# Key compression of a hybrid decoder layer: gathered rows packed by position in the block instead of by block

### What does this kernel compute?

```python
CMP_BLOCK = 32
HEAD_DIM = 128

def compress(rows, pos_emb, w):
    B, L, G, dh = rows.shape
    nb = L // CMP_BLOCK
    blocks = rows[:, :nb * CMP_BLOCK].reshape(B, nb, CMP_BLOCK, G, dh) + pos_emb[None, None, :, None, :]
    return jnp.einsum('bnlgd,lde->bnge', blocks, w)

def nsa_branch(q, q_pos, kc, vc, ks, vs, kw, vw, kw_pos, gates, p):
    ...
    ck = compress(kc, p['cmp_pos_k'], p['cmp_w_k'])
    cv = compress(vc, p['cmp_pos_v'], p['cmp_w_v'])
    ...
```

### What does the change do?

`kc` holds the same values in another order: before, the 32 positions of one block lie side by side, so the columns of one product are 32 elements apart; after, the columns of one product lie side by side, and the positions of one block are COLS elements (273 or 16) apart. The copies into `kc` (ScalarE for the prompt's own rows, VectorE for the pages and the position embedding) write with that stride, and a page's copy is split in two, one for each head.

```diff
--- before.py
+++ after.py
@@ -922,7 +922,7 @@
     with ExitStack() as es:
         sb = lambda name, shape, dt=F32: es.enter_context(sbuf(nc, f"{tag}_{name}", shape, dt))
         sem = lambda name: new_sem(nc, es, f"{tag}_{name}")
-        kc = sb("kc", [P, COLS * CMP]) if room is None else room[:, 0:COLS * CMP]
+        kc = sb("kc", [P, COLS * CMP])[:, :] if room is None else room[:, 0:COLS * CMP]
         page = sb("page", [P, PAGES, NG * P]) if nb else None
         wt = sb("w", [P, 2, LC, P])
         posn = sb("pos", [CMP, P])
@@ -935,6 +935,7 @@
         w_loaded = [sem(f"w_loaded{i}") for i in range(2)]
         block = es.enter_context(stage_block(nc))
         bias = n.cbias[:, m:m + 1]
+        by_column = kc.rearrange("p (l c) -> p c l", l=CMP)
         spread = nb * PAGES
         split = 0.6 if nb else 0.1
         page_at = lambda u: split * u / (spread + 1)
@@ -973,13 +974,12 @@
                     last.then_inc(turned, 1)
             yield split
             pe.wait_ge(gathered, 1 + (1 if own else 0))
-            kv = kc[:, :].rearrange("p (c l) -> p c l", l=CMP)
             for l in range(CMP):
                 i = l // LC
                 if l % LC == 0:
                     yield chunk_at(i)
                     pe.wait_ge(w_loaded[i % 2], 16 * (i // 2 + 1))
-                last = nc.tensor.matmul(ps[:, 0:COLS], wt[:, i % 2, l % LC, :], kv[:, :, l], start=(l == 0), stop=(l == CMP - 1))
+                last = nc.tensor.matmul(ps[:, 0:COLS], wt[:, i % 2, l % LC, :], kc[:, l * COLS:(l + 1) * COLS], start=(l == 0), stop=(l == CMP - 1))
                 if l % LC == LC - 1:
                     last.then_inc(w_used, 1)
 
@@ -993,7 +993,8 @@
             load_weights(0)
             load_weights(1)
             if own:
-                nc.scalar.copy(kc[:, 0:nown * CMP].rearrange("p (g t) -> p g t", g=NG), Z[:, 2 * m:2 * m + 2, 0:G.s0]).then_inc(gathered, 1)
+                nc.scalar.copy(by_column[:, 0:nown, :].rearrange("p (g c) l -> p g c l", g=NG),
+                               Z[:, 2 * m:2 * m + 2, 0:G.s0].rearrange("p g (c l) -> p g c l", l=CMP)).then_inc(gathered, 1)
             yield from load_pages(act, range(1, PAGES, 2))
             for i in range(2, CMP // LC):
                 yield chunk_at(i - 1.5)
@@ -1003,18 +1004,21 @@
         @block.vector
         def _(dve):
             for i in range(nb):
-                at = (nown + i * SB) * CMP
+                at = nown + i * SB
                 for pg in range(PAGES):
                     u = i * PAGES + pg
                     yield page_at(u + 0.5)
                     dve.wait_ge(turned, u + 1)
-                    nc.vector.tensor_copy(kc[:, at:at + NG * PAST].rearrange("p (g t) -> p g t", g=NG)[:, :, pg * P:(pg + 1) * P],
-                                          ps_t[:, u % 2, 0:NG * P].rearrange("p (g t) -> p g t", g=NG)).then_inc(saved, 1)
+                    for g in range(NG):
+                        c = at + g * NCMP + pg * (P // CMP)
+                        last = nc.vector.tensor_copy(by_column[:, c:c + P // CMP, :],
+                                                     ps_t[:, u % 2, g * P:(g + 1) * P].rearrange("p (c l) -> p c l", l=CMP))
+                    last.then_inc(saved, 1)
                     G.bg(pace * (u % 2))
             yield split
             if first:
                 dve.wait_ge(pos_turned, 1)
-                nc.vector.tensor_copy(kc[:, (COLS - 1) * CMP:COLS * CMP], ps_p[:, 0:CMP])
+                nc.vector.tensor_copy(by_column[:, COLS - 1, :], ps_p[:, 0:CMP])
             dve.drain().then_inc(gathered, 1)
             G.bg(4 * pace)
             yield 1.0
```

### What did one profiled run look like?

One profiled execution on the slowest core, in us unless ns is written; L12 is line 12 of the kernel. 1 busy time (PEld: TensorE's weight loads), 2 busy tenths in 40 slices (PEclk: granted clock), 3 DMA queues, 4 the chain that ended last, 5 costly groups with the idle time before them and its releaser, 6 DMA issues. The chain is left out here.

```text
span 5264.2 us, 42420 instructions
## 1 busy us (share of the span) xinstructions
PE 4065.3 (77%) x16480; PEld 3059.3 (58%) x16480; DVE 2697.2 (51%) x3961; ACT 438.1 (8%) x1011; POOL 1299.6 (25%) x790
## 2 busy tenths in 40 slices
PE   7798998899987878789768879873111499999962
PEld 6677886668876767667556667662111344444420
DVE  1121022131016977436648416657999866665576
ACT  1011010021001001201002200000000100000000
POOL 0000000000000344323434203414556222222246
PEclk9899999979998969879869859986555799999986
DMA  4433434423545989878878639966888699999998
GB/s 145 150 120 122 144 127 144 132 67 112 175 139 180 337 310 354 320 276 331 328 270 311 224 93 394 399 271 244 313 316 345 268 407 414 397 411 421 420 415 373
DMA packets 386426, 1410.64 MB, mean 268 GB/s; under 512 B 41938, under 2 KB 94914, under 8 KB 264386
## 3 DMA queue, kind: packets, MB, share of 16 engines
q0 software_dynamic: 113184, 824.23, 39.0%
q1 hardware_dynamic: 239650, 560.52, 29.8%
q10 hardware_dynamic: 33392, 23.19, 1.4%
HBM read 1380.32 MB, written 31.70 MB: 268 GB/s over the span
## 5 line engine op out<-in xcount | busy, mean ns | idle before, releaser
L2211 POOL DMA_INDIRECT ring<-in_peer_u,eid x256 | 478.3, 1868 | 2464.1 <-DVE gate L2297 1678.5
L2044 PE MATMUL m_ps<-hT,W 128*128 128x256 f32 (+1 forms) x3072 | 775.7, 410 | 57.0 <-DVEq L1018 18.5
L2044 PEld LDWEIGHTS m_ps<-hT,W 128*128 128x128 f32 x3072 | 618.8, 205 | 174.3 <-issue 30.2
L2216 DVE SCALAR_TENSOR_TENSOR ring<-ring,h 128x2048 f32<-128x2048 f32 x256 | 578.8, 2288 | 214.0 <-DMA ring<-in_peer_u,ex_eid 213.3
L2216 DVE SCALAR_TENSOR_TENSOR ring<-ring,hx 128x2048 f32<-128x2048 f32 x256 | 576.9, 2287 | 95.9 <-DMA ring<-in_peer_u,eid 57.3
L2211 POOL DMA_INDIRECT ring<-in_peer_u,ex_eid x256 | 392.9, 1535 | 608.3 <-DVE ring L2216 567.1
L2221 DVE SCALAR_TENSOR_TENSOR ex_s<-ring,ex_dots,ex_s 128x2048 f32<-128x2048 f32 x128 | 301.0, 2351 | 161.0 <-DMA ring<-in_peer_v,ex_eid 154.9
L2477 PE MATMUL ex_ps<-ex_right,ex_left 128*128 128x128 f32 x512 | 107.1, 376 | 352.8 <-DVE ex_left L2581 350.0
L2211 POOL DMA_INDIRECT ring<-in_peer_v,eid x128 | 219.5, 1715 | 549.8 <-DVE hx L2221 519.3
L537 PE MATMUL pr_ps<-hT,W 128*128 128x256 f32 (+1 forms) x1536 | 342.2, 386 | 4.3 <-DVEq L214 4.3
L2221 DVE SCALAR_TENSOR_TENSOR hx<-ring,dots,hx 128x2048 f32<-128x2048 f32 x128 | 301.0, 2352 | 69.1 <-DMA ring<-in_peer_v,eid 63.4
(11 more groups left out here) (519 smaller groups left out, 5394.8 us busy)
## 6 DMA issues: line engine op xcount, KB each, us to landing
W<-in_w_in SPq DMA_DIRECT2D x200, 1024.0 KB, 5.3
W<-in_w_branch SPq DMA_DIRECT2D x48, 1024.0 KB, 5.3
W<-in_w_out SPq DMA_DIRECT2D x32, 1024.0 KB, 6.4
ex_v<-in_peer_v SPq DMA_DIRECT2D x32, 1024.0 KB
hx<-in_peer_v SPq DMA_DIRECT2D x32, 1024.0 KB, 9.3
qT<-in_peer_v SPq DMA_DIRECT2D x32, 1024.0 KB, 9.1
h<-in_peer_v SPq DMA_DIRECT2D x32, 1024.0 KB, 9.4
W<-in_w_mem_kv SPq DMA_DIRECT2D x16, 1024.0 KB, 5.1
```

The source lines that it names most:

```text
L2044: last = nc.tensor.matmul(ps[:, b, 0:C], n.W.slot(unit)[:, k, b * P:(b + 1) * P], rows[:, k0 + k, 0:C], start=(first and k == 0), stop=(fi ...
L2211: nc.gpsimd.indirect_dma_start(pick.row, None, table, bass.IndirectOffsetOnAxis(ids, 0)).then_inc(pick.landed[0], 16)
L2216: nc.vector.scalar_tensor_tensor(pick.row, pick.row, 1.0, h, ALU.mult, ALU.mult, accum_out=out).then_inc(pick.used[0], 1)
```

### How fast was the old version?

| what | value |
|---|---|
| time, median of 3 runs | 5266.88 us (5251.06 to 5274.18) |
| the profiled execution | 5265.99 us, span 5264.2 us |
| PE busy | 4065.3 us (77%) |
| DVE busy | 2697.2 us (51%) |
| POOL busy | 1299.6 us (25%) |
| ACT busy | 438.1 us (8%) |
| DMA, mean over the span | 268 GB/s |

### What happened to the run time?

Run time stayed within half a per cent, down by 0.48%.

| | before | after |
|---|---|---|
| time, median of 10 runs each | 5252.94 us (5242.11 to 5274.18) | 5229.32 us (5220.36 to 5242.78) |
| ratio | | 0.9952, 95% interval 0.9940 to 0.9964 |
| the profiled execution | 5265.99 us, span 5264.2 us | 5220.67 us, span 5218.9 us |
| PE / DVE / ACT busy | 4065.3 / 2697.2 / 438.1 us | 4010.0 / 2705.6 / 439.8 us |

The change is worth 0.48% (0.36 to 0.60%), some 25 us (19 to 32) by the ratio; the medians are 23.6 us apart.

The account below looks back on a forecast made before the run. The prediction took TensorE to bound the first group's compression, busy for all 47.00 us of both stretches. From 5266.88 it took 29.0 us, with nothing from the second group: 5238, little lost behind, so 5239 us, range 5222 to 5262.

Parts of the forecast that it names:

- The size of the saving: First group's key and value compression beside the third merge: contiguous 273-column reads save TensorE 16 x 1.81 = 29.0 us.
- The weights: Weight loads in the first group's compression should keep up, having most of a chunk and the merge's products to land in.
- The extra copies: Page copies into kc: 64 more VectorE copies, at 422 ns each 27 us in total, fitting into 98.8 us idle.
- The feared other side: Strided half copies at 1.2 us, 154 us for all, make VectorE set the pages' pace: about 5278 us; slower 0.05.
- The second group: Second token group's 16-column products wait for weights by DMA, 30.2 us before the keys' alone, so give back nothing.
- How far the lead carries: Everything behind the compression, expert gathers at the end too, should start earlier by the 29.0 us, with little lost.
- The level: Starting time of the whole kernel, 5266.88 us, less 29.0 gives 5238; forecast 5239 us.
- faster and unchanged: Whole kernel's outcome, just past the half per cent bound: faster 0.52, same 0.43, slower 0.05.

### Why the prediction held, and where it was off

The main cause of the outcome is the distance between the columns that TensorE reads. With 32 elements between them, the 32 products of a series, and the merge's products between them, took 46.0 us of TensorE's time from the first weight load to the last; side by side they take 31.8 us. That is 14.2 us for keys and 14.2 us for values, 28.4 us, on an engine that was busy without a gap and at full granted clock in both stretches, before and after.

- **The size of the saving.** The prediction priced a contiguous column by the merge's products of 256 contiguous columns that run between the strided ones: 1.74 us for eight records, so 1.86 for 273 columns, against 3.67. (What it calls eight products are eight records, the four products of one chunk of weights; its sum counts by chunks and stands.) Measured was 1.85. The forecast of 29.0 us for both series became 29.1 by that pace (16 chunks, 1.82 us each), and 28.4 from first to last weight load, which leaves out the end of each series. That the stride does it, and no other part of the change, is shown: with the copies split but the order kept, the kernel took the time of before (ratio 1.0001, 0.9987 to 1.0014), and with the keys alone changed it got 16 us faster (8 to 24), with the keys' series at 31.8 us and the values' still at 46.0.
- **The weights.** They were expected to keep up with the faster chunks. They did: the first group's products show 0.0 us of idle time before them.
- **The extra copies.** 27 us more of VectorE work was given as what they add, to be hidden. They added 9.8 us (35.5 instead of 25.7): a half copy takes 371 ns with its strided write, not the 422 assumed, and neighbouring halves overlap (64 of 371 ns would be 23.7 us, and each group of 64 is busy for 17.8 at most). VectorE still waited 88.8 us for TensorE's transposes before these copies, and from the end of the keys' products to the start of the values' passed 67.7 us before and after (68 to 74 in the single executions of the four other kernels), so in the changed kernel none of it shows. The feared other side, strided writes of 1.2 us each that set the pace, did not come: 371 ns is 1.3 times the 284 ns of a half copy written side by side. Nor does the price of that side follow from its own figures: 154 us of copies are 128 more than the 25.7 of before and 29 more than the idle 98.8 could hide, which eats the saving; the further 10 us have no figure behind them.
- **The second group.** Its 16-column products were expected to give back nothing, since they wait for their weights. They waited 31.4 us before the keys' alone, where they had waited 30.2.
- **How far the lead carries.** It was 28.6 us right behind the compression, 29.5 if counted from the start of the keys' series, so the whole saving is there. At a point 1130 us later it was 27.4, but that is no proof: with the keys alone changed the lead there was 25.5 us in one execution, and with the copies split alone 3.7. At the end, the ratio gives 25 us (19 to 32). Whether a few of the 29 us are lost on the way can't be told from these runs: the interval holds both. In the one profiled pair the spans differ by 45.3 us, and 14.4 of them come from a later stretch of equal work that took 137.8 us at 0.81 of the clock instead of 152.2 at 0.74. Whether a shorter stretch there comes with the earlier start or by chance stays open.
- **The level.** The 5239 us counted down from 5266.88, the median of three runs. Ten runs of the kernel before have a median of 5252.94, so the step that was off is the starting point, by 14 us. The measured 5229.32 is 10 us below the forecast and inside the range. It is luck that the two misses partly cancel: the level 14 us too high, and the gain between the medians 4 us smaller than forecast (23.6 against 27.9). By the ratio the gain fell just short of the half per cent that the forecast put it past (0.48%, 0.36 to 0.60, against 0.53%), where faster and unchanged had been called nearly even.

Which distance costs was not part of the forecast. With columns 2 elements (8 bytes) apart a series took 32.4 us, with 4 elements (16 bytes) apart 47.4 us. So it is not the stride as such that halves the pace: it falls somewhere between 8 and 16 bytes from column to column. That fits a rule by which two neighbouring columns have to share 16 bytes; a plain bound on the distance would give the same two times, and no run tells them apart. Why 4 elements cost 1.4 us more than 32 is not shown either. The Trainium skill's page "SBUF — State Buffer" (the note on cachelines, section "Door 1: The DMA port swizzle") states that the memory has lines of 16 bytes and that at least two hits on a line are needed for full bandwidth; the two series agree with that. The same note puts the free distance for fp32 at 4 elements; measured, 4 elements cost all of it and 2 next to nothing, and the measurement decides.

### What carries over to other kernels?

Compare the start times of a float32 product's series with those of a contiguous one of the same stage: here 3.67 us for eight records against 1.74 gave the gain of TensorE's path within 1 us. Where a float32 matmul reads columns 4 or 32 elements apart, the two distances that cost here, and TensorE is the busy engine, move the stride to the copies that fill the tile, if their engine idles there (371 ns instead of 284 for each half page, on a VectorE that had 98.8 us to spare). Take the starting level from as many runs as the gain needs: a gain of half a per cent drowns in three runs that spread by 23 us.

### What did the runs show of the hardware that was not expected?

- Float32 columns 2 elements apart cost TensorE 0.6 us of a series of 31.8; 4 elements apart cost 15.6 us, and 32 elements 14.2, a little less than 4.
- A ScalarE copy of 128x512 from one SBUF tile to another took 618 ns when it wrote side by side and 1068 ns when it wrote with a stride of 273 elements, as its groups in the kernel before and in the changed one show:

```profile
L996 ACT COPY ring<-Zkv 128x512 f32<-128x512 f32 x2 | 1.2, 618 | 25.3 <-issue 25.3
...
L996 ACT COPY ring<-Zkv 128x512 f32<-128x512 f32 x2 | 2.1, 1068 | 25.1 <-PEq L194 24.5 <-issue 0.6
```

- VectorE's half copies that wrote in runs of 2 elements took 285 ns, the same as side by side (284); only single elements, 273 apart, took 371.
